# Three projection banks and one state bank, with each state update placed singly between projection matmuls

### What is the reference?

```python
def mlstm_chunk(carry, inp):
    C, n, m = carry
    q, k, v, ig, lf = inp
    ...
    s = jnp.einsum('bhtd,bhsd->bhts', q, k) * w_intra
    num = jnp.einsum('bhts,bhsv->bhtv', s, v) + w_inter[..., None] * jnp.einsum('bhtd,bhdv->bhtv', q, C)
    ...
    kw = k * w_state[..., None]
    C_new = decay[..., None, None] * C + jnp.einsum('bhsd,bhsv->bhdv', kw, v)
    n_new = decay[..., None] * n + jnp.sum(kw, axis=2)
    return (C_new, n_new, m_new), h

def hybrid_layer(x, pos0, n_lead, pool_buf, C, n, m, ...):
    hn = rmsnorm(x, norm_g)
    proj = jnp.einsum('btd,dn->btn', hn, w_in)
    a_pool, z_pool, q, k, v, o, z_m, i_pre, f_pre, g_pool, g_mlstm = split_projection(proj)
    ...
    y_mlstm = jax.nn.sigmoid(o) * h.astype(x.dtype) * jax.nn.silu(z_m)
    u = (jax.nn.sigmoid(g_pool) * jnp.einsum('btp,pd->btd', y_pool, w_branch_pool)
         + jax.nn.sigmoid(g_mlstm) * jnp.einsum('btm,md->btd', y_mlstm, w_branch_mlstm))
    x_out = x + jnp.einsum('btd,de->bte', u, w_out)
```

### What was edited?

One of the two `CU` banks becomes a third `PJ` bank, so a projection block waits for the evacuation three blocks back, and each update waits until VectorE has read the one before it. The updates that were issued in pairs are issued singly. Of the prompt state, dc 0 stays behind the chunk, dc 1 goes between the halves of the next k block, dc 2 behind that block and dc 3 between the halves of the v block. Of the sample's state, dc 0 comes behind the v block, dc 1 between the halves of o, dc 2 behind o and the scores, dc 3 between the halves of z. VectorE takes dc 1 of the prompt state before the norm of the output `y`, and dc 2 and 3 behind it. The cut diff:

```diff
-    PJ = [nc.alloc_psum_tensor("PJ%d" % i, [128, 512], F32) for i in range(2)]
+    PJ = [nc.alloc_psum_tensor("PJ%d" % i, [128, 512], F32) for i in range(3)]
     TP = nc.alloc_psum_tensor("TP", [128, 1024], BF16)
     ST = nc.alloc_psum_tensor("ST", [128, 512], F32)
     NUM = nc.alloc_psum_tensor("NUM", [128, 512], F32)
-    CU = [nc.alloc_psum_tensor("CU%d" % i, [128, 512], F32) for i in range(2)]
+    CU = nc.alloc_psum_tensor("CU", [128, 512], F32)
     SN = nc.alloc_psum_tensor("SN", [128, 512], F32)
...
-    BANKS = [PJ[0], PJ[1], CU[0], CU[1], NUM, SN]
+    BANKS = [PJ[0], PJ[1], PJ[2], CU, NUM, SN]
 
     def bank_of(key):
         u = pj_use[key]
-        return PJ[u % 2] if u < P2_FIRST else BANKS[(u - P2_FIRST) % 6]
+        return PJ[u % 3] if u < P2_FIRST else BANKS[(u - P2_FIRST) % 6]
...
             u = pj_use[key]
             if u < P2_FIRST:
-                if u >= 2:
-                    e.wait_ge(act_pj, pj_free[u - 2][1])
+                if u >= 3:
+                    e.wait_ge(act_pj, pj_free[u - 3][1])
...
-        def tokens(what, h, t):
+        def tokens(what, h, t, between=None):
 
             b = bank((what, h, t))
             w = weights((what, h))
             c0, c1 = cols(t)
             for kc in range(8):
+                if kc == 4 and between is not None:
+                    between()
                 ins = e.matmul(out=b[0:nt(t), :], lhsT=hnT[:, kc, c0:c1], rhs=w[:, kc, :], start=(kc == 0), stop=(kc == 7))
             ins.then_inc(pe_pj, 1)
...
         def cu_bank(n):
-            if n >= 2:
-                e.wait_ge(dve_cu, n - 1)
-            return CU[n % 2]
+            if n >= 1:
+                e.wait_ge(dve_cu, n)
+            return CU
 
         def chunk_update(h, c, dc0):
-            for dc in range(dc0, dc0 + 2):
+            for dc in (dc0,):
                 b = cu_bank(cu_pos(h, c, dc))
...
         def sample_update(h, c, dc0):
             e.wait_ge(dve_vm, CH(h, c))
-            for dc in range(dc0, dc0 + 2):
+            for dc in (dc0,):
                 b = cu_bank(cus_pos(h, c, dc))
...
-            tokens("k", h, 0)
             if h > 0:
+                tokens("k", h, 0, lambda: chunk_update(h - 1, 16, 1))
                 chunk_update(h - 1, 16, 2)
                 y_transpose(h - 1, 16)
-            tokens("v", h, 0)
+                tokens("v", h, 0, lambda: chunk_update(h - 1, 16, 3))
+            else:
+                tokens("k", h, 0)
+                tokens("v", h, 0)
             k_transpose(h, 0)
...
+            tokens("k", h, c, lambda: chunk_update(h, c - 1, 1))
             chunk_update(h, c - 1, 2)
             if c > 1:
                 y_transpose(h, c - 1)
-            tokens("v", h, c)
+            tokens("v", h, c, lambda: chunk_update(h, c - 1, 3))
             sample_update(h, c, 0)
             k_transpose(h, c)
-            tokens("o", h, c)
+            tokens("o", h, c, lambda: sample_update(h, c, 1))
             scores(h, c)
             sample_update(h, c, 2)
-            tokens("z", h, c)
+            tokens("z", h, c, lambda: sample_update(h, c, 3))
             mlstm(h, c)
             sample_num(h, c)
             chunk_update(h, c, 0)
...
-        chunk_update(NH - 1, 16, 2)
+        for dc in range(1, 4):
+            chunk_update(NH - 1, 16, dc)
         y_transpose(NH - 1, 16)
         y_transpose(NH - 1, 0)
...
-        def chunk_state(h, c, dc0):
+        def chunk_state(h, c, *dcs):
             cst = Cst[h % 2]
-            if c == 0 and dc0 == 0 and h >= 2:
+            if c == 0 and 0 in dcs and h >= 2:
                 e.wait_ge(Cp_out[h % 2], 16)
             if c > 0:
                 e.wait_ge(pool_cb, CH(h, c))
-            for dc in range(dc0, dc0 + 2):
+            for dc in dcs:
                 n = cu_pos(h, c, dc)
                 e.wait_ge(pe_cu, n + 1)
                 if c == 0:
-                    e.tensor_copy(out=cst[:, dc, :], in_=CU[n % 2][:, :]).then_inc(dve_cu, 1)
+                    e.tensor_copy(out=cst[:, dc, :], in_=CU[:, :]).then_inc(dve_cu, 1)
                 else:
-                    e.scalar_tensor_tensor(out=cst[:, dc, :], in0=cst[:, dc, :], scalar=decb[:, 4 * c + h:4 * c + h + 1], in1=CU[n % 2][:, :],
+                    e.scalar_tensor_tensor(out=cst[:, dc, :], in0=cst[:, dc, :], scalar=decb[:, 4 * c + h:4 * c + h + 1], in1=CU[:, :],
                                            op0=ALU.mult, op1=ALU.add).then_inc(dve_cu, 1)
...
-                e.scalar_tensor_tensor(out=cst[:, dc, :], in0=cst[:, dc, :], scalar=decb[:, dcol:dcol + 1], in1=CU[n % 2][:, :],
+                e.scalar_tensor_tensor(out=cst[:, dc, :], in0=cst[:, dc, :], scalar=decb[:, dcol:dcol + 1], in1=CU[:, :],
...
         def head_tail(h):
+            chunk_state(h, 16, 1)
             y_norm(h, 16)
-            chunk_state(h, 16, 2)
+            chunk_state(h, 16, 2, 3)
             stats_E(h)
             y_norm_E(h)
 
@@ -1100,9 +1107,10 @@
             chunk_state(h, 0, 0)
 
         def head_chunk(h, c):
+            chunk_state(h, c - 1, 1)
             if c > 1:
                 y_norm(h, c - 1)
-            chunk_state(h, c - 1, 2)
```

More of the change, by code:

```diff
@@ L652, in head_chunk @@
                     features("q", h, c // 4, fc)
-            tokens("k", h, c)
+            tokens("k", h, c, lambda: chunk_update(h, c - 1, 1))
             chunk_update(h, c - 1, 2)
@@ L1102, in head_chunk @@
         def head_chunk(h, c):
+            chunk_state(h, c - 1, 1)
             if c > 1:
                 y_norm(h, c - 1)
-            chunk_state(h, c - 1, 2)
+            chunk_state(h, c - 1, 2, 3)
             s = c - 1
```

### What did one profiled run look like?

The page is one execution under the profiler, slowest core; times in us unless marked ns, Lnnn a source line. Parts: engine busy times, 40 slices in busy tenths (PEclk is TensorE's granted clock), DMA queues, the critical chain, the costliest instruction groups (busy, mean ns, idle before and its releaser), DMA issues.

```text
span 1850.4 us, 27069 instructions; the slowest of 8 cores (1833.9 to 1850.4 us)
## 1 busy us (share of the span) xinstructions
PE 1547.2 (84%) x8404; PEld 702.1 (38%) x8404; DVE 932.4 (50%) x1579; ACT 525.5 (28%) x1007; POOL 988.0 (53%) x452
## 2 busy tenths in 40 slices
PE   2359988967888986999896888998699999989996
PEld 1133333333333332333332333433355444434442
DVE  1247667654666673766764567657233322212245
ACT  3523333322233331333332223333222211111122
POOL 3108898864888994888985679879100000000001
PEclk9759999987899997999997799999899999999998
DMA  9934555577444458335448644534702411282156
GB/s 189 202 58 119 144 142 134 139 176 131 116 127 148 137 171 169 119 125 148 137 152 179 104 137 148 149 113 136 144 11 36 97 48 46 69 154 80 46 154 228
DMA packets 130948, 234.15 MB, mean 127 GB/s; under 512 B 11227, under 2 KB 50011, under 8 KB 130794
## 3 DMA queue, kind: packets, MB, share of 16 engines
q1 hardware_dynamic: 89822, 193.01, 34.4%
q0 software_dynamic: 40992, 39.41, 15.4%
HBM read 182.74 MB, written 89.79 MB: 147 GB/s over the span
## 4 chain that ended last, share of the span: by engine, by line
PE 70%; DVE 13%; DMA 11%; issue 3%; ACT 1%; POOL 1%; SPq 1%; DVEq 0%; POOLq 0%; ACTq 0%
PE PJ L488 23%; PE PJ L496 8%; DVE qs L1109 6%; DMA ring<-w_in 4%; PE CU L547 4%; DVE Cst L1039 4%; PE CU L541 3%; PE SN L622 3%; PE NUM L601 3%; PE CU L730 2%; PE PJ L730 2%; DMA xt<-xp 2%; PE SN L730 2%; PE NUM L496 2%; PE CU L496 2%
## 5 line engine op out<-in xcount | busy, mean ns | idle before, releaser
L488 PE MATMUL PJ<-ring,hnT 128*128 128x512 bf16 (+1 forms) x2272 | 579.5, 401 | 54.2 <-DMA ring<-w_in 53.9
L1258 POOL TENSOR_SCALAR Cbf<-Cst,decb 128x2048 bf16<-128x2048 f32 x64 | 350.0, 5469 | 76.7 <-DVE Cst L1039 50.1
L1243 POOL TENSOR_SCALAR Csb<-Css,decb 128x2048 bf16<-128x2048 f32 x64 | 348.6, 5447 | 0.0
L488 PEld LDWEIGHTS PJ<-ring,hnT 128*128 128x128 bf16 (+1 forms) x2272 | 221.0, 103 | 325.6 <-issue 126.3
L1039 DVE SCALAR_TENSOR_TENSOR Cst<-Cst,decb,CU 128x512 f32<-128x512 f32 x256 | 179.5, 743 | 75.6 <-PE CU L541 75.2
L1049 DVE SCALAR_TENSOR_TENSOR Css<-Css,decb,CU 128x512 f32<-128x512 f32 x256 | 180.0, 745 | 53.5 <-PE CU L547 51.8
L496 PE MATMUL PJ<-hnT,ring 128*128 128x512 bf16 (+1 forms) x728 | 162.2, 378 | 0.0
L547 PE MATMUL CU<-vm,kwE 64*128 64x512 bf16 x256 | 81.6, 400 | 87.0 <-DVE vm L1110 87.0
L1233 POOL TENSOR_SCALAR rs<-ss 128x1 f32<-128x1 f32 (+2 forms) x34 | 6.6, 195 | 273.3 <-ACT sqe L935 209.7
L1229 POOL DMA_DIRECT2D ring<-w_in x28 | 25.9, 931 | 205.4 <-PE CU L496 139.7
L1109 DVE COPY qs<-qTE 128x16 bf16<-128x16 bf16 x64 | 119.8, 1872 | 0.0
(11 more groups left out here) (251 smaller groups left out, 2146.8 us busy)
## 6 DMA issues: line engine op xcount, KB each, us to landing
Css<-sC SPq DMA_DIRECT2D x64, 1024.0 KB, 8.6
C_s<-Css SPq DMA_DIRECT2D x64, 1024.0 KB, 6.6
ring<-w_in POOLq DMA_DIRECT2D x28, 1024.0 KB, 26.1
yTs<-ysp SPq DMA_DIRECT2D x32, 512.0 KB, 6.0
xt<-xp SPq DMA_DIRECT2D x16, 512.0 KB, 8.8
ysp<-yTb SPq DMA_DIRECT2D x16, 512.0 KB, 2.7
xr<-xp SPq DMA_DIRECT2D x16, 512.0 KB, 5.3
y_p<-yo SPq DMA_DIRECT2D x16, 512.0 KB, 3.4
```

The lines of the kernel that those rows point to most:

```text
L488: ins = e.matmul(out=b[0:nt(t), :], lhsT=hnT[:, kc, c0:c1], rhs=w[:, kc, :], start=(kc == 0), stop=(kc == 7))
L1243: e.tensor_scalar(out=Csb[c % 2][:, :, :], in0=Css[i % NSC][:, :, :], scalar1=decb[:, dcol:dcol + 1], scalar2=None, op0=ALU.mult).then_inc ...
L1258: e.tensor_scalar(out=Cbf[:, :, :], in0=Cst[h % 2][:, :, :], scalar1=decb[:, 4 * c + h:4 * c + h + 1], scalar2=None, op0=ALU.mult).then_in ...
```

### How fast was the old version?

| | before |
|---|---|
| time, median of 3 runs | 1853.7 us (1850.54 to 1853.89) |
| time of the profiled execution | 1851.93 us |
| its span, slowest core | 1850.4 us |
| spans of the 8 cores | 1833.9 to 1850.4 us |
| mean granted TensorE clock, by core | 0.925 to 0.936 |
| busy: TensorE matmul (PE) | 1547.2 us, 84% |
| busy: weight load (PEld) | 702.1 us, 38% |
| busy: VectorE (DVE) | 932.4 us, 50% |
| busy: ScalarE (ACT) | 525.5 us, 28% |
| busy: GpSimd (POOL) | 988.0 us, 53% |

### Did it help?

Slower: a run takes 1.2% more time than it did.

The changed kernel took 1877.2 us (median of 10 runs) beside 1853.61 us for the kernel before on the same chips. The ratio is 1.0116, with a 95% interval of 1.0088 to 1.0144: slower by 1.2%. The profiled execution after had a slowest core of 1874.1 us, the one before 1850.4 us. Yet the mean granted TensorE clock rose on every core, from 0.925 to 0.936 before to 0.948 to 0.964 after.

What follows compares the result with a forecast made beforehand. TensorE was taken to bound chunks with q, and vm held up on VectorE the others. Late updates (17 us) plus state-bank waits (13 us) made 30 us slower, less a little for overlap: 1879 us, range 1862 to 1894.

Steps and rivals of the forecast that it cites:

- the first mechanism: In 16 chunks with q, dc 2 and 3 come later and delay the first sample update: about 1.05 us each, 17 us.
- The second term: In each of 64 chunks, dc 3's sample update in z waits for VectorE to read dc 2: 0.2 us, 13 us total.
- Late updates behind q: Behind the q projections, dc 2 waits about 0.2 us and dc 3 comes 0.9 us later: 17 us in 16 chunks.
- A wait on the one state bank in z: Between the halves of z, dc 3's sample update waits until VectorE has read dc 2: 0.2 us a chunk, 13 us.
- The other 48 chunks hide the shift in their 1.79 us of idle time: In 48 chunks without q, the later prompt updates disappear in TensorE's 1.79 us idle before the first sample update.
- The third projection bank brings nothing: TensorE's waits before held none on an evacuation of PJ, so a third bank has nothing to remove.
- The way to the other side: Earlier, spread updates bring qs and vm sooner; a tenth of 1.79 us in 48 chunks gives 1845 us; faster 0.09.

### Why was the prediction right in the time, and where its sum was wrong?

The forecast was 1879 us (1862 to 1894), slower; 1877.2 us was measured. The outcome is made of parts that pull against each other, and runs of the parts show their shares:

- With the prompt state's new order alone (dc 1 between the halves of k, dc 2 behind k, dc 3 between the halves of v, VectorE's order with it) the kernel took 0.9931 of the time before: faster.
- With the sample's updates issued singly as well, between the halves of o and z, the ratio was 1.0052. Alone, these made it 1.0189.
- With the single state bank and the third projection bank on top, which is the whole change, it was 1.0116. The 95% intervals of these ratios reach about 0.003 to either side.

So the main cause of the net loss is that the pairs of sample updates were taken apart; the banks add the smaller rest. The late prompt updates in chunks that project q, which the prediction named first, cost time too: with only these put back behind the chunk and behind k, together with VectorE's order there (at changes of head as well), a chunk with q fell from 20.40 to 19.02 us and the kernel from 1840.1 to 1815.8 us. But the same order gave back more than that by the clock: 18 falls fewer at 2.27 us each, which makes 41 us by my estimate. The direction was right, and so was the first mechanism. The second term had the wrong cause and was too small, and a large term of the other sign was missing. That the number came out so close is luck.

- **Late updates behind q, put at 1.05 us a chunk and 17 us in 16 chunks.** The mechanism was right, and the sum about right by two errors. A chunk paid more, 1.38 us (20.40 against 19.02 us), but nearly all of it lies in 12 chunks: putting the updates back gave 16.6 us there and 1.4 us in the start and the changes of head, as a mean of the 8 cores (the time of the slowest core fell by 24 us). Of the 1.38 us, TensorE's waits are 0.58 us for `yln`, the norm of y, and 0.57 us for vm; with the updates put back it waits for neither. The chunk was mis-sized because I moved only dc 1 to 3. VectorE now also computes the norm of y behind dc 1: in the changed kernel it starts at 887.89, though its last input `GR` was done at 880.76 (880.04 and 0.72 us long). No run moved the norm alone.
- **A wait on the one state bank in z, put at 0.2 us in each of 64 chunks, 13 us in all.** This step named the wrong cause. A chunk without q lost 0.40 us (14.96 against 14.56). With two state banks back it still lost 0.31 us, and with the sample order alone, on the banks of before, 0.31 us too. The loss is in taking the pairs apart; the single bank adds 0.09 us. Added to the prompt order, on the banks of before, the single sample updates cost 15.7 us in the 48 chunks without q, 6.6 us in the 12 with q and 7.3 us at the changes of head (means of the cores), more than twice the 13 us of the forecast. In the changed kernel four o matmuls and then one sample matmul take 0.96 and 0.32 us from start to start (907.26, 908.22, 908.54); at the 0.216 us from start to start that these matmuls take in a row this would be 0.86 and 0.22.
- **The other 48 chunks hide the shift in their 1.79 us of idle time.** Right: with the prompt order alone they take 14.57 us, as before. Before, GpSimd is busy for 14.19 of the 14.56 us of such a chunk, and TensorE waits for vm, which VectorE finishes only as GpSimd's cast `Csb` ends. The Trainium skill, "SBUF — State Buffer", section "Who interferes with whom", says that GpSimd and some VectorE operations share a port pair that one of them locks for a whole instruction. The trace agrees: the copy `qs` of 16 columns, ahead of vm, took 2.44 us before, ending as `Csb` ended, and 0.17 us where no cast ran. In the kernel before:

```profile
876.03 0.17 DVE L1109 COPY qs<-qTE 128x16 bf16<-128x16 bf16 x1
...
885.42 5.45 POOL L1243 TENSOR_SCALAR Csb<-Css,decb 128x2048 bf16<-128x2048 f32 x1
...
888.45 2.44 DVE L1109 COPY qs<-qTE 128x16 bf16<-128x16 bf16 x1
```

- **The missing term: the clock.** I read one pair of chunks at full clock and took them for all. Before, 20.75 of 48 chunks without q (mean of the cores) had a fall of the granted clock from 1.00 to 0.50 for 3.4 us, at 2.27 us each (16.83 against 14.56 us): 47 us. After, there was none. The gain belongs to the prompt order: with that alone there were 2.75 falls, with the sample order alone 27. Without it the change would have cost about 67 us (an estimate: 19.6 us of mean span and these 47), far outside the range.
- **The third projection bank brings nothing.** Nothing speaks against it: no wait on an evacuation was in the list before. But no run changed this bank alone; with both banks changed and the order of before the kernel took 2060.5 us, through waits on the single state bank.
- **The way to the other side, a shorter wait on vm.** A part of the change is indeed faster (0.9931 for the prompt order alone), but not by that way: the wait on vm became shorter (1.60 us), and yet the chunk at full clock stayed at 14.57 us.

The terms at hand for the 8-core means: 12 chunks with q +28.9 us; 48 without q at +0.40 us, +19 us; clock -47 us; changes of head and start, with the other four chunks with q, +8.6 us; behind the heads -0.4 us. That makes +9 us of the measured 19.6. Of the other 10 us some 8 lie in 9 of the 48 chunks without q (72 of 384 on the 8 cores), which took 15.7 to 16.5 us. In every one of these a small VectorE operation near the end of the chunk, `nbP` or the one into `sm` behind it, took 1.0 to 1.3 us beside GpSimd's product `zs` and ended with it; in the other chunks both took about 0.2 us. The same was so in 44 of the 96 chunks with q (21.73 us in the mean, against 20.66 us for the others), so it is a part of their loss too. In the chunks at full clock before, and with the prompt order alone, none took over 0.8 us; with the sample order alone 11 of 168 such chunks without q and 16 of 96 with q had one. With the banks changed alone 368 of 384 had one. So both the single sample updates and the single state bank move these operations into each other; what that costs is read from the traces, as no run moved this collision alone.

Why the prompt order keeps the clock up is not shown, but the record says what goes with it. Before, TensorE waited 1.78 to 1.96 us for vm in all but 8 of 384 chunks without q; with the prompt order alone 1.41 to 1.73 us; in the changed kernel 1.22 to 1.58 us. Over all eight kernels, on their 8 cores, a fall came in 5 of the 2053 chunks without q whose longest wait was under 1.6 us, in 71 of 299 with one of 1.6 to 1.77 us, and in 368 of 720 with a longer one. So fewer falls go with a shorter longest wait, and not with less idle time in all. No run changed the length of this wait and nothing else.

### What carries over to other kernels?

Where an engine has slack in most iterations and none in every fourth, a new order must be costed in the iteration without slack, and for the in-order engine that consumes it as well: what stands behind a late instruction is late too. Two changes in one can hide each other: here the prompt order gained in three chunks of four, by the clock, and lost in the fourth, and the sample order lost in all. Such parts are best run one at a time: the prompt order kept out of the chunks with q, and nothing else of the change, took 0.9824 of the time before. And a chunk read at full clock is not all chunks: the granted clock of every chunk belongs to the sum before the change is priced.

### What did the runs show of the hardware that I had not expected?

- A granted clock that falls for 3.4 us behind waits of 1.8 us, in some chunks and not in others of the same make, costing 2.27 us each time; and a kernel with more idle time in shorter waits (the banks changed alone: 283.00 us for a head, PE busy 213.40 us, longest wait 1.77 us) that kept the clock at 1.00 in every chunk behind the first of a head.
- A single matmul of 64 rows, set between the halves of a block of eight, costs about 0.1 us on either side (0.96 and 0.32 us where 0.86 and 0.22 us would be the work). With two state banks, where its bank had been free for longer, it is the same: 0.31 us from the matmul before and 0.32 us to the next. The prompt state's single matmul of 128 rows, set in the same way in that kernel, took 0.22 us on either side, so the break by itself is not what costs.
- Small VectorE operations can be held while GpSimd works. In a long chunk with q of the changed kernel (21.81 us) a scaling of 4 columns, `nbP`, took 1.12 us beside GpSimd's product `zs` and ended with it, while its median there is 0.23 us:

```profile
227.34 1.27 POOL L1271 TENSOR_TENSOR zs<-to,zs 128x512 f32<-128x512 f32 x1 [0.21 <-POOL to L1268]
227.51 1.12 DVE L1130 TENSOR_SCALAR nbP<-nsP,decb 128x4 bf16<-128x4 f32 x1
```
